# First-stage projections in split parts: three single-pass products, three unit buffers

## The chip, the cores and the metric

One core of a Trainium2 chip runs the whole program. The metric is the device time of one execution, in microseconds (us), as the median of the runs. Engines by their names in the profile: PE is TensorE (PEld its weight loads), DVE is VectorE, ACT is ScalarE, POOL is GpSimd, SP is SyncE, which here only issues transfers. A transfer (DMA) belongs to the queue of the engine that issues it: q1 is SP's and ACT's weight loads, q10 ACT's other transfers, q0 GpSimd's.

## The reference

The program is a chain of two blocks on 512 tokens of width 1024, all in float32. The first block's first layer begins with a normalisation and one wide projection, whose columns are cut into the inputs of two attentions:

```
h = rms_norm(x, ev_mix_norm[i]) @ ev_w_in[i]
(q, k_c, v_c, k_s, v_s, k_w, v_w, gates, c_q, c_kv, k_rope) = jnp.split(h, split_at, axis=-1)
```

x has 512 rows, ev_w_in is 1024 by 1720: q has 512 columns, the six k and v parts 128 each, gates 24, c_q 256, c_kv 128, k_rope 32. Behind it come the compression of k_c and v_c, a sparse and a latent attention, feed-forward layers, a mixture of experts, and the second block. The change touches this first projection alone.

## The kernel before

Everything is written by hand for five engines that wait for each other by semaphores. Each engine has one program; the order of the work is the order in which its program is written. A matrix product writes one of 8 PSUM banks, which `claim` gives out in turn: the engine that reads a bank "drains" it, and a new claim of the same bank waits for that.

**Weights** go through a ring of 5 slots of 1 MB in SBUF. `take_slot` (L617) and `chunk` put a load on a list; SP's program walks that list in order (`load`, L1526), and before it loads a slot again it waits for the release that the user of the slot has noted. A load may have several parts, and its user waits for all of them.

**Two ways to multiply.** In full precision, TensorE multiplies float32 directly (`fmajor` L829, `fmajor_by`, and the product at L1046); the profile shows two records for each such matmul. The other way, which the later stages use, has both operands as a high part (rounded to TensorE's shorter float type) and a low part (the rest): `matmul3` (L652) makes three passes, high by high, high by low, low by high. The weights are parted by GpSimd in units of 128 x 512 (`split`, L2182): it waits for the load, waits for the buffer of the unit to come free, makes the high part (L2193) and then the low part (L2195). There are 6 unit buffers. `fmajor3` (L670) multiplies from two units, and releases the first in the middle of the product. The inputs x of such a stage are parted by ACT (high) and DVE (low, L2592).

**The first stage.** ACT normalises x; TensorE turns it in 8 pieces of 128 tokens by 512 features (L874); DVE copies each piece out of its bank with the gain into `xnT` (`gain`, L2598). When the last piece is drained, TensorE starts. `normed` (L883) runs over the groups q0 to q3, ks, kw, cq, ckv, kc, and then the latent heads: for each group `mm1` (L1013) makes its products, and one group later a small product makes the mean of squares (L900), from which ACT and DVE finish the group (L1748 to L1763, L2645). By group, the products of the projection are: q0 to q3 one each; ks: two for the compression inputs ("cz"), one for ks; kw: the values "vs" (4 token blocks by 256 columns, L1046) and kw; cq two; ckv one for gates and rotary key ("kr", 56 columns) and one for ckv. Then kc, the compression products (L1068), begins. The weights are 7 loads: two of 4 x 128 rows by 512 columns for q, one for cz, two for ks, vs and kw, one for cq, one (in two parts) for kr and ckv.

**What runs beside it.** Behind q1, TensorE multiplies a small table (L1030); ACT copies it and issues one store of 8 rows, each written 128 times (t_skew, L1800), 2.5 MB in all; ACT reads it back, skewed, in group ckv (L1806). GpSimd, behind its wait for the tables (`tables_in`, L2217), parts the finished heads q0 to q3, ks, kw as they come (`part_heads`, L2220): high part (L2227), low part (L2229), two stores to DRAM (L2232). It has two buffers for this, so a head waits until the stores of the head before the last have landed. When TensorE has filled the bank of ckv, GpSimd loads the heads back (L2255, L2241), over the memory of `xnT` and `x_hi`, which is the same. SP loads x, two chunks of weights, the constants (the tables), then the other chunks.

Of the kernel before, what the change touches and what calls it, by code (L numbers as in the profile page):

```python
# [59 lines left out]
UNITS = 6  # L60
ROUND = 12582912.0
# [82 lines left out]
def build(nc, A, out, upto=99):  # L144
    ctx = ExitStack()
    with ctx:
# [118 lines left out]
        unit_buf = unit_r[:, :].rearrange("p (u a n) -> p u a n", u=UNITS, a=2)  # L265
        unscaled = region(21504, 2, T)
# [324 lines left out]
        def _(pe):  # L591
# [44 lines left out]
            def split_chunk(stage, *parts, order=(0, 1, 2, 3)):  # L636

                slot = take_slot(parts, False)
                size = max(p[0] + p[1] * p[2] for p in parts)
                mine = []  # L640
                for a in order[0:size // UNIT]:
                    mine.append(len(units))
                    units.append([stage, ring[:, slot * SLOT + a * UNIT:slot * SLOT + (a + 1) * UNIT],
                                  (slot_landed[slot], landed[slot]), None])
                chunks[-1][2] = (S("units_split"), len(units))
                return mine

            def unit(n):
                pe.wait_ge(S("units_split"), n + 1)
                return unit_buf[:, n % UNITS, 0, :], unit_buf[:, n % UNITS, 1, :]  # L650

# [361 lines left out]
            def mm1(g):  # L1013
                name = g["name"]
                key = ("g1", name, "raw", 0)
                if name[0] == "q":
                    t0 = int(name[1])
                    if t0 == 0:
                        mm1.q = WideRows(W_in[:, 0:512])
                    fmajor_by(key, lambda k: mm1.q(k)[:, P * t0:P * t0 + P])  # L1020
                    if t0 == 3:
                        mm1.q.release(key)
# [10 lines left out]
                elif name == "ks":  # L1033

                    w = chunk((0, KD, 256, W_in[:, 512:768]))
                    fmajor(("cz", 0), w, 256, 0, P)
                    fmajor(("cz", 1), w, 256, P, P, release=True)
                    mm1.kv = WideRows(W_in[:, 768:1280])
                    fmajor_by(key, lambda k: mm1.kv(k)[:, 0:P])
                elif name == "kw":  # L1040

                    for t in range(NT):
                        ps = claim(("vs", t))
                        for k in range(KD):
                            both = mm1.kv(k).rearrange("p (b a n) -> p b a n", b=2, a=2)[:, :, 1, :]
                            ins = pe.matmul(ps[:, 0:256], xnT[:, k, t * P:(t + 1) * P], both, start=k == 0, stop=k == KD - 1)  # L1046
                        fill(ins, ("vs", t))
                    fmajor_by(key, lambda k: mm1.kv(k)[:, 2 * P:3 * P])
                    mm1.kv.release(key)
                elif name == "cq":  # L1050
                    w = chunk((0, KD, 256, W_in[:, 1304:1560]))
                    fmajor(key, w, 256, 0, P)
                    fmajor(("g1", name, "raw", 1), w, 256, P, P, release=True)
                elif name == "ckv":
                    w = chunk((0, KD, 160, W_in[:, 1560:1720], 184), (160, KD, 24, W_in[:, 1280:1304], 184))
                    ps = claim(("kr",))
                    fill(fmajor(None, w, 184, P, 56, rows_at=64, reuse=ps), ("kr",))
                    fmajor(key, w, 184, 0, P, release=True)
# [560 lines left out]
        def _(act):  # L1619
# [173 lines left out]
            def pre1(g):  # L1793
# [25 lines left out]
                elif g["name"] == "kc":  # L1819
                    act.wait_ge(S("rowbuf_clear"), 3)  # L1820
                    ps = wait_filled(act, ("kr",))
                    act.activation(krT[64:96, :], ps[64:96, :], ACT.Copy)
                    drain(act.activation(krT[96:120, :], ps[96:120, :], ACT.Sigmoid), ("kr",))
# [344 lines left out]
        def _(pool):  # L2168
# [13 lines left out]
            def split(stage, most=None):  # L2182

                while split_n[0] < len(units) and units[split_n[0]][0] == stage and most != 0:
                    n = split_n[0]
                    split_n[0] += 1
                    most = None if most is None else most - 1
                    _, raw, loaded, _ = units[n]
                    pool.wait_ge(*loaded)
                    if n >= UNITS:  # L2190
                        pool.wait_ge(*units[n - UNITS][3])
                    hi, lo = unit_buf[:, n % UNITS, 0, :], unit_buf[:, n % UNITS, 1, :]
# [349 lines left out]
        def _(dve):  # L2542
# [40 lines left out]
            def gain(s, t, half):  # L2583
# [12 lines left out]
                else:  # L2596
                    g = vcol(name, g0 + 4 * half, 4).unsqueeze(2).broadcast_to([P, 4, P])
                    drain(dve.tensor_tensor(xnT[:, 4 * half:4 * half + 4, t * P:(t + 1) * P],  # L2598
                                            ps[:, :].rearrange("p (k q) -> p k q", k=4), g, ALU.mult), key)
# [672 lines left out]
```

## Time and profile before

| what | us |
|---|---|
| median of three runs (lowest, highest) | 2764.03 (2761.84, 2764.39) |
| the profiled execution: own time | 2766.07 |
| the profiled execution: span in the profile | 2764.3 |
| TensorE busy in the span | 2668.6 |
| GpSimd busy in the span | 1609.5 |
| DVE busy in the span | 1164.6 |

The own time of an execution is a little longer than the span, which runs from the first to the last instruction. Times in views are microseconds from the start of the span. A timeline merges like instructions that follow each other into one row with their count; the part in brackets is the idle time of the engine before the row, and what ended it. A merged row's duration runs from its first start to its last end, and ends of matmuls overlap the next start, so a pace is read from starts.

### The profile page before, as it was taken

To read this page: it belongs to the slowest core of one execution; us is meant where nothing else is said; L and a number is where in the kernel's file an instruction comes from. 1 tells how busy PE (TensorE), PEld (TensorE's weight loads), DVE (VectorE), ACT (ScalarE), POOL (GpSimd) and SP (SyncE) were. 2 spreads that over 40 slices of the span, in tenths; PEclk is the share of its full clock that TensorE was granted. 3 is DMA by queue.
4 is the path that set the end of the run, shared out by engine and by line. 5 is a ranking of instruction groups with operands and counts; after the bars stand their busy time and mean duration, and the time that the engine had idled before them with its cause. 6 is when DMAs were issued, how large, how long until landed. Compare 5 with 4: busy or idle time off the path is not lost.

```text
span 2764.3 us, 36674 instructions
## 1 busy us (share of the span) xinstructions
PE 2668.6 (97%) x13787; PEld 2142.2 (77%) x13787; DVE 1164.6 (42%) x2147; ACT 766.2 (28%) x1812; POOL 1609.5 (58%) x1778
## 2 busy tenths in 40 slices
PE   7999899999999899999999899899999998999999
PEld 3536578888888799999989576788888876788887
DVE  1156623213256323222243626557165347365372
ACT  2256621001110223232322414522022226421120
POOL 2235477777777431524362353578788662688785
PEclk9999999999999999999999999999999999999999
DMA  6741033233433399989899522433332312533331
GB/s 190 177 107 31 1 89 95 84 107 103 140 117 91 109 265 280 276 267 299 251 282 286 190 62 76 119 92 99 99 100 69 100 46 102 139 92 95 100 100 42
DMA packets 449183, 371.06 MB, mean 134 GB/s; under 512 B 16926, under 2 KB 388327, under 8 KB 448362
## 3 DMA queue, kind: packets, MB, share of 16 engines
q1 hardware_dynamic: 429504, 321.62, 39.4%
q0 software_dynamic: 12240, 33.00, 4.0%
q10 hardware_dynamic: 7258, 14.03, 2.1%
q8 instruction: 113, 1.85, 0.3%
q14 instruction: 68, 0.56, 0.1%
HBM read 335.59 MB, written 32.41 MB: 133 GB/s over the span
## 4 chain that ended last, share of the span: by engine, by line
PE 90%; DVE 4%; issue 2%; ACT 2%; DMA 1%; POOL 1%; ACTq 0%; DVEq 0%; SPq 0%; POOLq 0%
PE bank L654 19%; PE bank L656 19%; PE bank L655 19%; PE bank L836 15%; PE bank L848 2%; PE bank L1268 1%; PE bank L1252 1%; PE bank L931 1%; PE bank L1269 1%; PE bank L1270 1%; PE bank L900 1%; PE bank L948 1%; PE bank L957 1%; PE bank L914 1%; PE bank L717 1%
## 5 line engine op out<-in xcount | busy, mean ns | idle before, releaser
L2195 POOL TENSOR_TENSOR unit_parts<-ring,unit_parts 128x512 fp32r<-128x512 f32 x580 | 807.8, 1393 | 48.4
L2193 POOL TENSOR_SCALAR unit_parts<-ring 128x512 fp32r<-128x512 f32 x580 | 427.3, 737 | 359.6 <-PE bank L656 323.5
L654 PE MATMUL bank<-x_hi,unit_parts 128*128 128x512 f32 x1408 | 553.2, 393 | 0.8 <-issue 0.8
L656 PE MATMUL bank<-x_hi,unit_parts 128*128 128x512 f32 x1408 | 548.4, 389 | 0.0
L655 PE MATMUL bank<-x_lo,unit_parts 128*128 128x512 f32 x1408 | 548.0, 389 | 0.0
L836 PE MATMUL bank<-arena,ring 128*128 128x160 f32 x2816 | 384.8, 299 | 0.8 <-ACT arena L1902 0.8
L836 PEld LDWEIGHTS bank<-arena,ring 128*128 128x128 f32 x2816 | 383.4, 190 | 1.8 <-ACT arena L1902 1.0
L654 PE MATMUL bank<-unit_parts,hid_parts 128*128 128x512 f32 x784 | 307.9, 393 | 2.4 <-DVE hid_parts L2724 1.8
L654 PEld LDWEIGHTS bank<-x_hi,unit_parts 128*128 128x128 f32 x1408 | 264.5, 188 | 57.8 <-issue 2.8
L656 PEld LDWEIGHTS bank<-x_hi,unit_parts 128*128 128x128 f32 x1408 | 264.3, 188 | 55.6
L655 PEld LDWEIGHTS bank<-x_lo,unit_parts 128*128 128x128 f32 x1408 | 264.5, 188 | 54.3 <-issue 1.0
L655 PE MATMUL bank<-unit_parts,hid_parts 128*128 128x512 f32 x784 | 305.2, 389 | 0.0
L656 PE MATMUL bank<-unit_parts,hid_parts 128*128 128x512 f32 x776 | 302.3, 390 | 0.0
L2154 ACT ACTIVATE arena<-arena,vec 128x512 f32<-128x512 f32 x88 | 71.9, 817 | 464.4 <-DVE arena L3222 464.4
L2735 DVE TENSOR_TENSOR x<-bank,x 128x512 f32<-128x512 f32 x80 | 55.2, 691 | 331.7 <-PE bank L656 331.7
L2789 DVE TENSOR_TENSOR arena<-bank,arena 128x160 f32<-128x160 f32 x88 | 28.6, 324 | 359.7 <-PE bank L836 352.2
L654 PEld LDWEIGHTS bank<-unit_parts,hid_parts 128*128 128x128 f32 x784 | 147.2, 188 | 33.6 <-issue 3.9
L655 PEld LDWEIGHTS bank<-unit_parts,hid_parts 128*128 128x128 f32 x784 | 147.3, 188 | 30.4 <-issue 0.5
L656 PEld LDWEIGHTS bank<-unit_parts,hid_parts 128*128 128x128 f32 x776 | 145.7, 188 | 30.7
L2994 DVE TENSOR_TENSOR ring_lo<-ring,down_hi 128x1024 fp32r<-128x1024 f32 x88 | 111.5, 1300 | 51.5 <-ACT down_hi L1917 31.7
L3226 DVE SCALAR_TENSOR_TENSOR arena<-arena,vec 128x511 f32<-128x511 f32 x88 | 79.0, 898 | 77.9 <-ACT arena L2154 77.9
L1917 ACT ACTIVATE down_hi<-ring 128x1024 fp32r<-128x1024 f32 x88 | 92.7, 1060 | 66.9 <-PE bank L1270 52.5
(398 smaller groups left out, 3602.6 us busy)
## 6 DMA issues: line engine op xcount, KB each, us to landing
ring<-in_moe_w_gate SPq DMA_DIRECT2D x88, 512.0 KB, 6.6
ring<-in_moe_w_up SPq DMA_DIRECT2D x88, 512.0 KB, 7.4
ring<-in_w_up SPq DMA_DIRECT2D x88, 512.0 KB, 5.1
ring<-in_moe_w_down SPq DMA_DIRECT2D x40, 1024.0 KB, 5.7
ring<-in_w_down SPq DMA_DIRECT2D x16, 1024.0 KB, 5.0
ring<-in_od_w_in SPq DMA_DIRECT2D x24, 512.0 KB, 4.5
ring<-in_ffn_w_gate SPq DMA_DIRECT2D x22, 512.0 KB, 4.0
ring<-in_ffn_w_up SPq DMA_DIRECT2D x22, 512.0 KB, 5.3
```

The costliest lines, as they stand in the source:

```text
L654: pe.matmul(ps, a[0], b[0], start=start, stop=False)
L655: pe.matmul(ps, a[0], b[1], start=False, stop=False)
L656: return pe.matmul(ps, a[1], b[0], start=False, stop=stop)
L836: ins = pe.matmul(ps[rows_at:rows_at + m, 0:n], w[:, k * width + at:k * width + at + m], src[:, k, :], start=k == 0, stop=k == KD - 1)
L848: ins = pe.matmul(ps[:, :], weights(k), xnT[:, k, :], start=k == 0, stop=k == KD - 1)
L1917: act.activation(down_hi[:, n % DOWN_HI, :], raw, ACT.Copy).then_inc(S("down_rounded"), 1)
L2154: act.activation(acc[:, 2 * a + n % 2, :], unscaled[:, a, :], ACT.Identity, scale=vcol("conv_w_2", 132 * l + 88 + f), bias=vcol("conv_b_2" ...
L2193: pool.tensor_scalar(hi, raw, 1.0, 1.0, ALU.mult, ALU.mult).then_inc(S("units_rounded"), 1)
L2195: pool.tensor_tensor(lo, raw, hi.bitcast(F32), ALU.subtract).then_inc(S("units_split"), 1)
L2735: drain(dve.tensor_tensor(xs, ps[:, :], xs, ALU.add), key)
L2994: dve.tensor_tensor(lo, raw, down_hi[:, n % DOWN_HI, :].bitcast(F32), ALU.subtract)\
L3226: link(dve.scalar_tensor_tensor(out=o[:, 1:T], in0=b[:, 0:T - 1], scalar=vcol("conv_w_2", 132 * l + 44 + f), in1=o[:, 1:T], op0=ALU.mult, ...
```

## The change

The first stage's products become split products. DVE writes the high part of each turned piece into `x_hi` and four low parts into `x_lo` (`gain`). The weights are loaded by columns of 128 (512-byte rows), so that a load of two parts is four units of four 128 x 128 blocks; there are now 9 loads: q0 and q1, q2 and q3, cz, ks, vs (its two column blocks side by side), kw, cq, kr, ckv. The units, 28 in all, get three buffers of their own (two in `hid_parts`, one at the start of `unit_parts`); the later stages keep their six, and their first unit waits for the last use of the third buffer. A slot of the ring is now free when its units are parted, not when the products have read it. GpSimd parts 8 units (all of q) ahead of head q0, four behind each of the heads q0 to q3, and the last four behind head ks. The product of kr fills rows 0 to 55 of its bank instead of 64 to 119.

```
+FIRST_UNITS = 3
...
+        first_buf = [part.rearrange("p (a n) -> p a n", a=2) for part in
+                     (hid_r[:, 9216:10240], hid_r[:, 10240:11264], unit_r[:, 0:2 * UNIT])]
+        def unit_before(n):
+            if units[n][0] == "first":
+                return units[n - FIRST_UNITS][3] if n >= FIRST_UNITS else None
+            at = n - first_units()
+            if at == 0:
+                return units[max(m for m in range(n) if m % FIRST_UNITS == 2)][3]
+            return units[n - UNITS][3] if at >= UNITS else None
...
             def mm1(g):
+                columns = lambda c0: (KD, P, W_in[:, c0:c0 + P])
                 if name[0] == "q":
                     t0 = int(name[1])
-                    if t0 == 0:
-                        mm1.q = WideRows(W_in[:, 0:512])
-                    fmajor_by(key, lambda k: mm1.q(k)[:, P * t0:P * t0 + P])
-                    if t0 == 3:
-                        mm1.q.release(key)
+                    if t0 % 2 == 0:
+                        mm1.us = split_chunk("first", (0, *columns(P * t0)), (KD * P, *columns(P * t0 + P)))
+                    fmajor3(key, mm1.us[2 * (t0 % 2):2 * (t0 % 2) + 2])
...
-                    w = chunk((0, KD, 256, W_in[:, 512:768]))
-                    fmajor(("cz", 0), w, 256, 0, P)
-                    fmajor(("cz", 1), w, 256, P, P, release=True)
-                    mm1.kv = WideRows(W_in[:, 768:1280])
-                    fmajor_by(key, lambda k: mm1.kv(k)[:, 0:P])
+                    us = split_chunk("first", (0, *columns(512)), (KD * P, *columns(640)))
+                    fmajor3(("cz", 0), us[0:2])
+                    fmajor3(("cz", 1), us[2:4])
+                    fmajor3(key, split_chunk("first", (0, *columns(768))))
...
+                    us = split_chunk("first", (0, KD, P, W_in[:, 896:1024], 2 * P), (P, KD, P, W_in[:, 1152:1280], 2 * P))
+                    ps = [claim(("vs", t)) for t in range(NT)]
+                    for k in range(KD):
+                        hi, lo = unit(us[k // 2])
+                        both = slice(k % 2 * 256, k % 2 * 256 + 256)
+                        for t in range(NT):
+                            tk = slice(t * P, (t + 1) * P)
+                            ins = matmul3(ps[t][:, 0:256], (x_hi[:, k, tk], x_lo[:, k, tk]), (hi[:, both], lo[:, both]),
+                                          k == 0, k == KD - 1)
...
+                    fmajor3(key, split_chunk("first", (0, *columns(1024))))
...
+                    us = split_chunk("first", (0, *columns(1304)), (KD * P, *columns(1432)))
+                    fmajor3(key, us[0:2])
+                    fmajor3(("g1", name, "raw", 1), us[2:4])
...
+                    us = split_chunk("first", (0, KD, 32, W_in[:, 1688:1720], P), (32, KD, 24, W_in[:, 1280:1304], P))
+                    fmajor3(("kr",), us)
+                    fmajor3(key, split_chunk("first", (0, *columns(1560))))
...
                     pool.wait_ge(*loaded)
-                    if n >= UNITS:
-                        pool.wait_ge(*units[n - UNITS][3])
+                    if unit_before(n):
+                        pool.wait_ge(*unit_before(n))
...
+            split("first", 8)
             for th in range(4):
                 wait_drained(pool, ("g1", f"q{th}", "raw", 0))
                 part_heads(qT[:, th, :], th * T, T)
+                split("first", 4)
             for at, name, src in ((4 * T, "ks", ksT), (5 * T, "kw", kwT)):
                 wait_drained(pool, ("g1", name, "raw", 0))
                 part_heads(src, at, T)
+                split("first")
...
                     g = vcol(name, g0 + 4 * half, 4).unsqueeze(2).broadcast_to([P, 4, P])
+                    if s == "od_ffn":
+                        drain(dve.tensor_tensor(xnT[where], raw, g, ALU.mult), key)
+                        return
+                    link(dve.tensor_tensor(x_hi[where], raw, g, ALU.mult))
+                    for k in range(4):
+                        one = (slice(None), 4 * half + k, where[2])
+                        ins = dve.scalar_tensor_tensor(out=x_lo[one], in0=raw[:, k, :], scalar=vcol(name, g0 + 4 * half + k),
+                                                       in1=x_hi[one].bitcast(F32), op0=ALU.mult, op1=ALU.subtract)
+                    drain(ins, key)
```

## Rows read from the trace of the kernel before

**Rows 1.** The page: busy time by engine, and the chain that ended last.

```profile
PE 2668.6 (97%) x13787; PEld 2142.2 (77%) x13787; DVE 1164.6 (42%) x2147; ACT 766.2 (28%) x1812; POOL 1609.5 (58%) x1778
...
PE 90%; DVE 4%; issue 2%; ACT 2%; DMA 1%; POOL 1%; ACTq 0%; DVEq 0%; SPq 0%; POOLq 0%
```

**Rows 2.** Timeline of TensorE: start us, duration us, line, operation, operands, count.

```profile
22.15 14.00 PE L848 MATMUL bank<-xnT,ring 128*128 128x512 f32 x32 [0.94 <-DVE xnT L2598]
...
35.99 0.60 PE L1003 MATMUL bank<-cst,arena 128*128 128x128 f32 x4
...
99.71 15.67 PE L836 MATMUL bank<-xnT,ring 128*128 128x512 f32 x32 [2.44 <-DVE arena L2645]
...
130.14 1.88 PE L900 MATMUL bank<-arena,cst 128*128 128x512 f32 x4
...
131.85 14.40 PE L1068 MATMUL bank<-arena,ring 128*128 128x62 f32 x128
...
151.09 3.02 PE L1111 MATMUL bank<-arena,ring 128*96 128x512 f32 x4
```

**Rows 3.** Windows: stretch, busy time by engine, granted clock, DMA share, GB/s.

```profile
100.00:104.00 4.00, 4.00 (x6) 1.50 (x5) 0.00 (x0) 0.00 (x0) 2.67 (x4) 0.58 1.03 293
...
104.00:106.00 2.00, 2.00 (x6) 0.96 (x5) 0.00 (x0) 0.00 (x0) 0.00 (x0) 0.99 1.01 307
...
430.00:480.00 50.00, 50.00 (x222) 41.40 (x222) 17.33 (x20) 5.77 (x10) 38.07 (x37) 1.00 0.37 106
```

**Rows 4.** Timeline of DVE at the start, and of its low parts in a later stage.

```profile
16.45 1.47 DVE L2598 TENSOR_TENSOR xnT<-bank,vec 128x512 f32<-128x512 f32 x2 [0.64 <-PE bank L874]
...
381.26 4.23 DVE L2592 SCALAR_TENSOR_TENSOR x_lo<-bank,vec,x_hi 128x128 fp32r<-128x128 f32 x16 [6.50 <-ACT x_hi L1724]
```

**Rows 5.** Timeline of TensorE in a split stage: first and last of 57 passes.

```profile
419.61 0.39 PE L654 MATMUL bank<-x_hi,unit_parts 128*128 128x512 f32 x1
...
432.31 0.39 PE L656 MATMUL bank<-x_hi,unit_parts 128*128 128x512 f32 x1
```

**Rows 6.** Timeline of GpSimd: heads of the first stage, a unit of a later one.

```profile
41.67 0.61 POOL L2227 TENSOR_SCALAR unit_parts<-arena 128x512 fp32r<-128x512 f32 x1 [30.23 <-DVE arena L2645]
...
43.93 1.19 POOL L2232 DMA_DIRECT2D head_parts<-unit_parts  x2 [0.30 <-POOL unit_parts L2229]
...
71.92 0.61 POOL L2227 TENSOR_SCALAR unit_parts<-arena 128x512 fp32r<-128x512 f32 x1 [19.65 <-DMA head_parts<-unit_parts]
...
130.60 2.48 POOL L2255 DMA_DIRECT2D x_hi<-head_parts  x4 [8.28 <-PE bank L836]
...
344.44 0.62 POOL L2193 TENSOR_SCALAR unit_parts<-ring 128x512 fp32r<-128x512 f32 x1
...
345.14 1.27 POOL L2195 TENSOR_TENSOR unit_parts<-ring,unit_parts 128x512 fp32r<-128x512 f32 x1
```

**Rows 7.** Timelines of the issuing queues of ACT and SP.

```profile
38.41 0.30 ACTq L1800 DMA_DIRECT2D t_skew<-arena  x1
...
3.75 1.15 SPq L1611 DMA_DIRECT2D cst<-in_constants  x1
...
53.44 0.37 SPq L1539 DMA_DIRECT2D ring<-in_ev_w_in  x1
```

**Rows 8.** Transfers: name, queue, count, KB each, median us from issue to landing.

```profile
cst<-in_constants SPq DMA_DIRECT2D x1, 2074.5 KB, 18.1
...
ring<-in_ev_w_in SPq DMA_DIRECT2D x1, 1024.0 KB, 44.1
...
ring<-in_mla_w_uq SPq DMA_DIRECT2D x1, 768.0 KB, 14.2
```

**Rows 9.** Queues: packets, MB, share of 16 engines; 75 to 90 us, then 97 to 99.

```profile
q10 hardware_dynamic: 275, 0.70, 40.3%
...
q1 hardware_dynamic: 275, 0.28, 5.8%
...
q10 hardware_dynamic: 7, 0.01, 2.2%
```

More of the change, by code:

```diff
@@ L265, in build, with unit_parts, first_units @@
         unit_buf = unit_r[:, :].rearrange("p (u a n) -> p u a n", u=UNITS, a=2)
+        first_buf = [part.rearrange("p (a n) -> p a n", a=2) for part in
+                     (hid_r[:, 9216:10240], hid_r[:, 10240:11264], unit_r[:, 0:2 * UNIT])]
+        def unit_parts(n):
+            if units[n][0] == "first":
+                buf = first_buf[n % FIRST_UNITS]
+            else:
+                buf = unit_buf[:, (n - first_units()) % UNITS]
+            return buf[:, 0, :], buf[:, 1, :]
+        def first_units():
+            return sum(u[0] == "first" for u in units)
+        def unit_before(n):
+            if units[n][0] == "first":
+                return units[n - FIRST_UNITS][3] if n >= FIRST_UNITS else None
[3 more added lines that the diff above has]
+            return units[n - UNITS][3] if at >= UNITS else None
         unscaled = region(21504, 2, T)
@@ L638, in split_chunk @@
                 slot = take_slot(parts, False)
-                size = max(p[0] + p[1] * p[2] for p in parts)
+                size = max(p[1] * p[4] if len(p) > 4 else p[0] + p[1] * p[2] for p in parts)
                 mine = []
@@ L649, in unit @@
                 pe.wait_ge(S("units_split"), n + 1)
-                return unit_buf[:, n % UNITS, 0, :], unit_buf[:, n % UNITS, 1, :]
+                return unit_parts(n)
             def matmul3(ps, a, b, start, stop):
@@ L1033, in mm1 @@
                 elif name == "ks":
-                    w = chunk((0, KD, 256, W_in[:, 512:768]))
-                    fmajor(("cz", 0), w, 256, 0, P)
-                    fmajor(("cz", 1), w, 256, P, P, release=True)
-                    mm1.kv = WideRows(W_in[:, 768:1280])
-                    fmajor_by(key, lambda k: mm1.kv(k)[:, 0:P])
-                elif name == "kw":
[L1042 to L1049, printed above, removed]
+                    us = split_chunk("first", (0, *columns(512)), (KD * P, *columns(640)))
@@ new lines, in mm1 @@
+                    fmajor3(("cz", 0), us[0:2])
+                    fmajor3(("cz", 1), us[2:4])
+                    fmajor3(key, split_chunk("first", (0, *columns(768))))
+                elif name == "kw":
+                    us = split_chunk("first", (0, KD, P, W_in[:, 896:1024], 2 * P), (P, KD, P, W_in[:, 1152:1280], 2 * P))
[7 more added lines that the diff above has]
+                                          k == 0, k == KD - 1)
+                            if k == KD - 1:
+                                fill(ins, ("vs", t))
+                        if k == KD - 1:
+                            units[us[3]][3] = filled_sem(("vs", NT - 1))
+                        elif k % 2:
+                            release_rows(ins, us[k // 2])
+                    fmajor3(key, split_chunk("first", (0, *columns(1024))))
@@ L1821, in pre1 @@
                     ps = wait_filled(act, ("kr",))
-                    act.activation(krT[64:96, :], ps[64:96, :], ACT.Copy)
-                    drain(act.activation(krT[96:120, :], ps[96:120, :], ACT.Sigmoid), ("kr",))
+                    act.activation(krT[64:96, :], ps[0:32, :], ACT.Copy)
+                    drain(act.activation(krT[96:120, :], ps[32:56, :], ACT.Sigmoid), ("kr",))
                     for kv in range(2):
@@ L2189, in split @@
                     pool.wait_ge(*loaded)
-                    if n >= UNITS:
-                        pool.wait_ge(*units[n - UNITS][3])
-                    hi, lo = unit_buf[:, n % UNITS, 0, :], unit_buf[:, n % UNITS, 1, :]
+                    if unit_before(n):
+                        pool.wait_ge(*unit_before(n))
+                    hi, lo = unit_parts(n)
                     pool.tensor_scalar(hi, raw, 1.0, 1.0, ALU.mult, ALU.mult).then_inc(S("units_rounded"), 1)
@@ L2597, in gain @@
                     g = vcol(name, g0 + 4 * half, 4).unsqueeze(2).broadcast_to([P, 4, P])
-                    drain(dve.tensor_tensor(xnT[:, 4 * half:4 * half + 4, t * P:(t + 1) * P],
-                                            ps[:, :].rearrange("p (k q) -> p k q", k=4), g, ALU.mult), key)
+                    where = (slice(None), slice(4 * half, 4 * half + 4), slice(t * P, (t + 1) * P))
+                    raw = ps[:, :].rearrange("p (k q) -> p k q", k=4)
+                    if s == "od_ffn":
[7 more added lines that the diff above has]
+                    drain(ins, key)
             def norm_stage(s):
```

7 lines of the change are left out of this document (removed).

## The prediction

> **What bounds the kernel now.** I read the page first. TensorE is busy for 97% of the span and carries 90% of the chain that ended last [rows 1], so the change is worth what it does to TensorE's time in the first stage, and everything behind is shifted as a block. The change touches only the stretch up to the compression products at 131.85 us. Next came TensorE's timeline of it [rows 2]: query products from 22.15 us, cq from 99.71, compression from 131.85. A product of 8 full-precision steps of 512 columns takes 6.9 us (two of them from 22.15 to 35.99). The reader should see one idle gap, 2.44 us ahead of cq. The windows around it show its price: from 100 to 104 us the granted clock is 0.58, then full again [rows 3]; it is half for most of that time. So 4 us lost 0.42 x 4 = 1.7 us. I call this **a dip** and charge it wherever TensorE sits idle for 2.4 us or more. Last came the queues and transfers [rows 7 to 9], which say what the stage's weights wait for.
>
> **The products.** A split product makes three passes where one full-precision matmul stood. In a stage that already works so, 56 passes lie between 419.61 and 432.31 [rows 5]: 0.227 us each, 24 a product, 5.44 us instead of 6.9. The values product (96 passes of 256 columns, between ks and kw) has no row; a pass lies between half of 0.227 and the whole, 10.9 to 21.8 us, against some 14 before (its 64 records of half the columns at half of 0.43). The compression products, 62 columns wide, make 128 records in 14.40 us, 0.113 each [rows 2], which excludes a floor far above half; I take 0.12, 11.5 us. From the queries to kw there are 8 products of 6.9 and the values, 69.2 before, and 8 x 5.44 + 11.5 = 55.0 after; behind, cq (2), kr and ckv are 4 products, 27.6 before and 21.8 after. Alone this would save **20.0 us**. Four terms stand against it.
>
> **DVE at the start.** Before, DVE turns each of 8 banks with one operation (two in 1.47 us, [rows 4]), and TensorE starts when the last is done. Now a bank takes that operation (0.70), a wait for its own result, and four operations of 128x128 for the low part. Sixteen of exactly this kind took 4.23 us elsewhere [rows 4]: 0.26 each. The wait has no row on DVE; GpSimd's like it, between the two operations of a unit, is 0.08 [rows 6]. A bank is 0.70 + 0.08 + 4 x 0.26 = 1.82 us; 8 of them from 16.45 end at 31.0, and TensorE starts there instead of at 22.15. Bounds: without the waits 30.4; twice the pitch on the four would be 39, but the row is of this very operation, so I keep 33 as the upper end. TensorE will have been idle since about 21, so a dip follows: the second query product ends at 31.0 + 1.7 + 10.9 = 43.6 instead of 36.0.
>
> **GpSimd.** Its first split stands behind its wait for the tables, issued on SP's queue at 3.75 [rows 7], landed 18.1 us later [rows 8], at 21.9. The 2 MB of weights that lie ahead of them now come in rows of 512 bytes; the stage that loads such rows moves 106 GB/s at a share of 0.37 [rows 3], 286 GB/s at full share, so 2 MB take 7.3 us; before they took a part of that. I take 2 us more, tables at 24; 7.3 would be 29. A unit takes 1.97 us (344.44 to 346.41, [rows 6]), so the three buffers are full by 30, hidden behind DVE. From then on a unit feeds 2.72 us of TensorE, and a head costs GpSimd 3.45 us (41.67 to 45.12, its two DMA issues included, [rows 6]). Four units and a head are 11.3 us against TensorE's 10.9 and a mean product's 0.86 (two in 1.71, 130.14 to 131.85, [rows 2]): level, so GpSimd's work costs nothing while its waits are short. One is not: head 2 may be split only when head 0 has been written out. Before, that write was issued at 43.93 and GpSimd got on at 71.92 [rows 6], 28 us later. Now it is issued at about 55 and done by 83. Unit 16, in the middle of the values, stands behind head 2 on GpSimd: ready at 83 + 3.45 + 1.97 = 88, wanted at 82 (43.6 + 5 products 27.2 + half the values 5.8 + some 5 of mean and table products). That stops TensorE for up to 6 us with a dip, but ahead of a longer wait.
>
> **The cq weights.** This term decides. After the second query product ACT issues the store of the bias table, at 38.41 [rows 7], 2.3 us behind it. Its last packets are seen behind 97 us [rows 9], 60 us after the issue. While it runs, the weight queue (q1) advances one for one with it (q10): 275 packets each from 75 to 90 us [rows 9]. The load of the cq weights, issued at 53.44 [rows 7], landed after 44.1 us [rows 8], at 97.5, as the store ended. That was just in time. Now the store is issued at 43.6 + 2.3 = 45.9 and ends at about **106**. The cq load goes into the ring slot that the last query units free; unit 7 is split at about 51 (its buffer comes free in the middle of the third query product), so the load is again behind the store, and has 2048 rows of 512 bytes instead of 1024 of 1 KB: twice the packets to bring through. One for one it can't finish before the store; what is left (half of 1 MB at 286 GB/s is 1.8 us) lands at about 108. After a split of 2 us and a hand-over TensorE starts cq at **110.5** instead of 99.71: 10.8 later. The 14.2 us saved in the products between are gone in this wait. SP's queue is in order: kr, ckv and the first compression weights stand behind cq, but are wanted only from 122 on.
>
> **From cq to compression.** Before, 32.14 us with a dip. Now 21.8 for four products, 2.6 for three mean products, 1.7 for the dip: 26.1. Units 24 to 27 and head ks (3.45) hide behind cq's 10.9. Compression starts at 136.6: **+4.8**.
>
> **Behind it.** GpSimd's loads of the query parts were issued at 130.60 [rows 6], 1.3 us before compression; they wait for the last head's write, and that head is now split only behind unit 27, so they come at about its start. The mla_w_uq weights took 14.2 us [rows 8] and are wanted at 151.09 [rows 2], 19.2 us into the stage. Query loads that stand closer ahead of them make them late by 0 to 4 us; I take **+1**. The ring turns two chunks further; no row prices that, and I take 0, 1 either way.
>
> **Sum.** +4.8 + 1 = **+5.8 us**. The profiled execution took 2766.07 us with a span of 2764.3, 2.0 above the median of three runs, 2764.03; on the median the sum is **2770**, on an execution like the profiled one 2772. The forecast's own range: DVE 2 later, the mla weights 3 later, the store 3 shorter, the cq rest 2 shorter: 2765 to 2776.
>
> **Rivals.**
> *The cq weights come in time* (not slower). If the load gets more than one packet for one of the store's, TensorE bounds the stage. It spent 77.6 us from 22.15 to 99.71, 69.2 in products; 55.0 + 8.4 + 1.7 from 31.0 puts cq at 96.1 and compression at 122.2: 9.6 faster, 2754.4; with the wait at unit 16 and its dip (5 in sum) 4.6 faster, 2759.4. It decides if the load lands before 94 to 99. Against it: 275 to 275. The Trainium skill, DMA: Bandwidth & Descriptors, "Queues, rings and completion order", says that an engine drains a whole packet of a ring, typically 9 to 17 descriptors and up to 64, before it turns to the next. By that a turn could carry many 512-byte rows, and this rival's time would be the result; the trace's one for one speaks against it. Chance 0.15.
> *Head 0's write ends only with the store* (much slower). It holds GpSimd at head 2 until 106; unit 16 is ready at 111, half the values, kw, a mean product (12.1) and a dip follow, cq at 125, compression at 149 to 151: +18, 2782. The 28 us of before speak against it. Chance 0.08.
> *The change does less than it says*: passes slower than 0.227 while GpSimd works beside them. At 0.25 the four products behind cq take 24 us: 2.2 more, 2772. Chance 0.07.
> The forecast has 0.65; 0.05 is left for what I don't see.
>
> **How the numbers follow.** About 0.2% (5.5 us) is what a measurement of this kernel can tell from no change: 2758.5 to 2769.5 counts as the same. The forecast's range lies on both sides; of its 0.65, 0.37 is slower and 0.28 the same. The first rival gives 0.07 faster, 0.08 same; the other two 0.11 slower, 0.04 same; the rest 0.02, 0.01, 0.02. In sum faster 0.09, same 0.41, slower 0.50. The range of 8 in 10 takes in the forecast's and reaches to the first rival's upper end: 2760 to 2777.
>
> **What would show it.** Queries start at 30 to 33 us, the granted clock near half; the store's issue near 46; the cq load lands at 106 to 109; TensorE's longest idle time ends with cq's first pass, released by GpSimd's split; compression at 135 to 139. If cq starts before 100, the cq term is wrong and the first rival holds. If the long wait lies in the values, GpSimd's heads bound the stage.

## The result, and the profile after

The changed kernel takes **2805.24 us** (median; 2798.91 to 2810.59), the kernel before 2764.21 beside it: a ratio of 1.0146, 95% interval 1.0116 to 1.0177. That is 41 us slower, where the prediction had 6 us and a range that ended at 2777. The profiled execution took 2810.55 us with a span of 2808.7, 44.4 us above the span of before.

The page after, its line of busy time and its chain, answers to [rows 1]:

```profile
PE 2663.5 (95%) x13915; PEld 2171.9 (77%) x13915; DVE 1175.4 (42%) x2179; ACT 765.7 (27%) x1812; POOL 1662.0 (59%) x1834
...
PE 87%; DVE 4%; issue 3%; DMA 2%; ACT 2%; POOL 1%; another core or an unknown queue 0%; ACTq 0%; DVEq 0%; POOLq 0%
```

TensorE is busy 5 us less than before and the span is 44 us longer: the time went into waits. First the stage that the change rewrites. TensorE's timeline after, against [rows 2] (start, duration, line, operation, operands, count, idle time before and its releaser):

```profile
29.48 0.79 PE L679 MATMUL bank<-x_hi,hid_parts 128*128 128x512 f32 x1 [8.34 <-DVE x_lo L2639]
...
43.23 0.60 PE L1028 MATMUL bank<-cst,arena 128*128 128x128 f32 x4
...
46.13 0.39 PE L680 MATMUL bank<-x_lo,hid_parts 128*128 128x512 f32 x1
...
51.15 0.39 PE L681 MATMUL bank<-x_hi,unit_parts 128*128 128x512 f32 x1
...
78.41 0.36 PE L679 MATMUL bank<-unit_parts,x_hi 128*128 128x256 f32 x1 [2.51 <-issue]
...
91.37 0.28 PE L681 MATMUL bank<-unit_parts,x_lo 128*128 128x256 f32 x1
...
109.50 0.76 PE L679 MATMUL bank<-x_hi,unit_parts 128*128 128x512 f32 x1 [11.53 <-POOL unit_parts L2225]
...
136.00 14.40 PE L1098 MATMUL bank<-arena,ring 128*128 128x62 f32 x128
...
174.00 1.07 PE L939 MATMUL bank<-arena,cst 96*96 96x512 f32 x2 [2.90 <-DVE arena L2687]
```

The reader should see that this is the forecast, nearly row by row: queries at 29.48, cq at 109.50 behind 11.5 us of idle time, compression at 136.00, 4.15 later than before. The waits of GpSimd and the queues behind them, against [rows 6, 9]: GpSimd's timeline, then ACT's issue of the store, then the packets of the weight queue (q1) and the store's queue (q10) from 75 to 90 us and of the store's from 104 to 107.

```profile
23.58 0.61 POOL L2223 TENSOR_SCALAR hid_parts<-ring 128x512 fp32r<-128x512 f32 x1 [12.15 <-DMA cst<-in_constants]
...
80.08 0.62 POOL L2257 TENSOR_SCALAR unit_parts<-arena 128x512 fp32r<-128x512 f32 x1 [5.22 <-DMA head_parts<-unit_parts]
...
107.40 0.61 POOL L2223 TENSOR_SCALAR unit_parts<-ring 128x512 fp32r<-128x512 f32 x1 [11.56 <-DMA ring<-in_ev_w_in]
...
167.90 2.36 POOL L2299 DMA_DIRECT2D hid_parts<-head_parts  x4 [5.43 <-DMA head_parts<-unit_parts]
```

```profile
45.65 0.30 ACTq L1830 DMA_DIRECT2D t_skew<-arena  x1
```

```profile
q10 hardware_dynamic: 273, 0.70, 39.6%
...
q1 hardware_dynamic: 273, 0.14, 3.9%
...
q10 hardware_dynamic: 3, 0.00, 0.1%
```

The store is issued at 45.65 us and its last packets pass behind 104, as [rows 7, 9] had it before, 7 us later.

Windows of the stretches in which TensorE starts again, against [rows 3]: the granted clock is at the lower of its two levels (1.2 of 2.4 GHz), 0.50, from 29 to 35 us and from 109 to 113.

```profile
29.00:35.00 6.00, 5.52 (x13) 4.37 (x14) 0.42 (x2) 0.00 (x0) 0.41 (x1) 0.50 0.25 64
...
109.00:113.00 4.00, 3.50 (x8) 2.81 (x9) 0.00 (x0) 0.00 (x0) 3.83 (x5) 0.50 1.07 342
```

The stage hands over 6.3 us late (attention's first matmul starts at 219.64, before at 213.3), and so far the sum held. The other 38 us lie where the change has no line. When the starts of the same matmuls in the two traces are compared, the lag is 6.3 us at 1000 us, 12 at 1570, 30 at 1770 and 44.5 from 2361 on. The two large jumps have the same place: the output stage that ends each layer of the second block. There attention holds two of the ring's five slots (3 and 4) until its last product, and SyncE moves the state's outputs about in 32 small transfers, which ACT's gelu and then the glu product wait for. SyncE's issues there in the kernel before:

```profile
1721.25 0.43 SPq L1539 DMA_DIRECT2D ring<-in_w_out  x1
1721.73 0.51 SPq L1539 DMA_DIRECT2D ring<-in_ssm_w_glu  x1
1722.28 0.47 SPq L1539 DMA_DIRECT2D ring<-in_w_out  x1
1736.29 29.10 SPq L1586 DMA_DIRECT2D arena<-arena  x32
1765.44 1.13 SPq L1539 DMA_DIRECT2D ring<-in_w_out  x2
```

and after:

```profile
1733.91 0.43 SPq L1569 DMA_DIRECT2D ring<-in_w_out  x1
1770.12 0.38 SPq L1569 DMA_DIRECT2D ring<-in_ssm_w_glu  x1
1770.54 0.83 SPq L1569 DMA_DIRECT2D ring<-in_w_out  x1
1771.42 21.27 SPq L1616 DMA_DIRECT2D arena<-arena  x32
1792.72 1.13 SPq L1569 DMA_DIRECT2D ring<-in_w_out  x2
```

The lines of code are the same; the slots, by the program's numbers, are not. Before, the three loads went into slots 0, 1 and 2 and were issued within 1.5 us; the moves followed when their data was ready. The changed kernel makes nine loads in the first stage where seven were, so the loads behind it sit two slots further round. Here the first falls into slot 2 and the second, the glu weights, into slot 3, which attention holds. SyncE issues in the order of its program: it waits 36 us for that slot, and the moves stand behind it. With the lag of 12 us their first would have gone out at about 1748; it goes out at 1771.42. What they make late is in the waits of ACT and GpSimd from 1730 to 1802 (us in total, times, longest), and in TensorE's timeline at the glu product in the two layers:

```profile
ACT arena L2160 <- DMA arena<-arena: 20.5, 2, 11.0
...
POOL unit_parts L2223 <- DMA ring<-in_w_out: 17.3, 2, 12.2
```

```profile
1794.61 6.39 PE L1523 MATMUL bank<-arena,ring 128*128 128x512 f32 x8 [15.87 <-issue]
...
2399.94 5.80 PE L1523 MATMUL bank<-arena,ring 128*128 128x512 f32 x8 [14.22 <-issue]
```

The profile names no releaser for these two waits; by the program the product waits for the gelu, and the gelu for the moves. In the kernel before, TensorE's idle time at the two places is 1.19 and 1.74 us:

```profile
1767.31 3.67 PE L1493 MATMUL bank<-arena,ring 128*128 128x512 f32 x8 [1.19 <-issue]
...
2357.57 3.67 PE L1493 MATMUL bank<-arena,ring 128*128 128x512 f32 x8 [1.74 <-issue]
```

The second block turns through three slots only while attention holds the other two, and by the program's numbers its second layer's output stage begins at slot 1. There the third load is the one that waits, again 36 us, with the moves behind it:

```profile
2340.41 0.51 SPq L1569 DMA_DIRECT2D ring<-in_ssm_w_glu  x1
2377.09 0.37 SPq L1569 DMA_DIRECT2D ring<-in_w_out  x1
2377.51 20.51 SPq L1616 DMA_DIRECT2D arena<-arena  x32
```

So 14.7 and 12.5 us are idle time. The rest of each jump is the clock: the product itself takes 6.39 and 5.80 us instead of 3.67, since TensorE, idle for 16 us, starts again at the lower level (granted clock 0.50 from 1785 to 1800 in the windows).

### The profile page after: what moved, and what is told of

It reads as the page before. It is cut to its first block, busy times and chain, and to the rows that moved or that the text cites. A ratio compares the mean times of both kernels' runs of the same rounds, so it can differ in the third digit from the quotient of the medians.

```text
span 2808.7 us, 37059 instructions
## 1 busy us (share of the span) xinstructions
PE 2663.5 (95%) x13915; PEld 2171.9 (77%) x13915; DVE 1175.4 (42%) x2179; ACT 765.7 (27%) x1812; POOL 1662.0 (59%) x1834
## 4 chain that ended last, share of the span: by engine, by line
PE 87%; DVE 4%; issue 3%; DMA 2%; ACT 2%; POOL 1%; another core or an unknown queue 0%; ACTq 0%; DVEq 0%; POOLq 0%
PE bank L679 19%; PE bank L681 19%; PE bank L680 19%; PE bank L861 13%; PE bank L1298 1%; PE bank L1282 1%; DMA head_parts<-unit_parts 1%; PE bank L956 1%; PE bank L1299 1%; PE bank L1300 1%; PE bank L925 1%; PE bank L973 1%; PE bank L982 1%; PE bank L939 1%; PE bank L742 1%
## 5 line engine op out<-in xcount | busy, mean ns | idle before, releaser
L2225 POOL TENSOR_TENSOR unit_parts<-ring,unit_parts 128x512 fp32r<-128x512 f32 x589 | 818.5, 1390 | 49.2
L2223 POOL TENSOR_SCALAR unit_parts<-ring 128x512 fp32r<-128x512 f32 x589 | 434.2, 737 | 408.0 <-PE bank L681 332.3
L679 PE MATMUL bank<-x_hi,unit_parts 128*128 128x512 f32 x1436 | 566.1, 394 | 12.3 <-POOL unit_parts L2225 11.5
L681 PE MATMUL bank<-x_hi,unit_parts 128*128 128x512 f32 x1436 | 560.5, 390 | 0.0
L680 PE MATMUL bank<-x_lo,unit_parts 128*128 128x512 f32 x1436 | 560.1, 390 | 0.0
L679 PEld LDWEIGHTS bank<-x_hi,unit_parts 128*128 128x128 f32 x1436 | 270.5, 188 | 71.1 <-issue 15.4
L680 PEld LDWEIGHTS bank<-x_lo,unit_parts 128*128 128x128 f32 x1436 | 270.4, 188 | 56.3 <-issue 1.2
L681 PEld LDWEIGHTS bank<-x_hi,unit_parts 128*128 128x128 f32 x1436 | 270.1, 188 | 56.3
```

The lines of the kernel that those rows point to most:

```text
L679: pe.matmul(ps, a[0], b[0], start=start, stop=False)
L680: pe.matmul(ps, a[0], b[1], start=False, stop=False)
L681: return pe.matmul(ps, a[1], b[0], start=False, stop=stop)
```

## The experiments

The theory after this reading: **the ring's phase**. A load that falls on a held slot stops SyncE, and the moves behind it come late. The rivals: something else that the change leaves behind (its unit buffers, a shifted clock), or a phase that costs in any place but the written one. For the wait of the cq weights, the theory is the prediction's (the store shares the queues with them); its rival is the slot that they wait for.

**rot_back**: all of the change, and the ring turned by three more, so that from the first output projection on every load has its old slot.

```
+            slot_at[0] = (slot_at[0] + 3) % SLOTS
             tmajor3("out1", "out1", KD, ...
```

> The changed kernel with the ring turned three slots further at the first output projection, so that every later load of weights lands in the slot that it had in the kernel before; the first stage stays as changed. Theory (the rise is mostly the ring's phase: with it turned by two, the load of the glu weights in the second block's output stage is queued in a slot that attention still holds, and the moves behind it on SyncE come late): only the first stage's lag of 6.3 us is left, 2770.5 us, within 2767 and 2774. Rival (something else that the change leaves behind, such as the unit buffers' new turn or the later position of the clock): the phase changes nothing, 2798 to 2811.

Measured: 2767.27 us, ratio 1.0013 (0.9996 to 1.0030), before 2764.06 on that chip. One line of bookkeeping takes back 38 of the 41 us. The theory held. That the remaining 3 us are less than the first stage's lag fits its profile, in which the lag shrinks from 4.7 at 220 us to 0.1 at 352 us, in a stretch where the granted clock is below full in both traces at different places.

**rot_only**: none of the change, and the ring turned by two at the same line of the kernel before.

```
+            slot_at[0] = (slot_at[0] + 2) % SLOTS
             tmajor3("out1", "out1", KD, ...
```

> The kernel before, with nothing of the change but the ring turned two slots further at the first output projection. Theory (ring's phase): the first stage stays at 0, the expert stage loses some 6 us and the two output stages of the second block lose 15 to 17 us each, 2764 + 38 = 2802 us, within 2796 and 2806. Rival (the phase is harmless): 2764 within 3.

Measured: 2794.66 us, 1.0112 (1.0084 to 1.0141), 31 us slower. The phase alone, without a single new instruction of the change, makes most of the loss. It is 7 less than expected. Matmul by matmul against the trace of before, this run is 4.8 us ahead by 352 us (the granted clock is 1.00 in it from 300 to 360 us, in the trace of before 0.91 to 0.95) and 6.1 by 947; then it loses 2.3 by 1534, 17.6 more by 1770 and 14.9 in the second layer. The two output stages repeat, the 6 us of the expert stage do not.

**fix_reset**: all of the change, and the ring always set back to slot 0 when an output stage of the second block begins. The kernel before has that line, but only for a ring that stands at 3 or beyond, which is where it stood.

```
-                if slot_at[0] >= SLOTS - HELD_SLOTS:
-                    slot_at[0] = 0
+                slot_at[0] = 0
```

> The changed kernel, with one line altered: at the start of each output stage of the second block the ring is set back to slot 0 whatever its position, so that the three loads ahead of the moves go to the three slots that attention does not hold. Theory (held slot): the lags of 17 and 16 us at the two output stages go, the expert stage's 6 us stay: 2764 + 6.3 + 5.7 = 2776 us, within 2772 and 2780. Rival 1 (the phase acts in the expert stage alone and the output stages only pass on a lag): 2798 to 2811. Rival 2 (the moves are late for another reason): the same, with the transfer of the moves still waited for by 10 to 20 us.

Measured: 2772.82 us, 1.0033 (1.0018 to 1.0049). 32 of the 41 us lie in the two output stages. Against rot_back 5.5 us are left, which is what the expert stage lost in the trace of after; the two intervals overlap, and in this run's profile that loss is a stretch at the lower clock (0.50 from 1560 to 1570), which the profile of after doesn't show there. What the phase does in the expert stage I leave open.

**moves_first**: all of the change, phase two, nothing set back; only the moves are issued behind the first load instead of behind the third. The load into the held slot goes out no sooner: it now stands behind the moves.

```
-                y_moves.append((len(chunks) + SLOTS - HELD_SLOTS, l))
+                y_moves.append((len(chunks) + 1, l))
```

> The changed kernel, with the moves of the two output stages put on SyncE after the first load of weights instead of after the third, so that they no longer stand behind a load that waits for a held slot; that load itself (the glu weights in the first layer) still waits. Theory (the moves behind the waiting load are what costs): the arena moves are in time, most of the 32 us go, and what the glu weights and the output weights still cost is a few us: 2777 us, within 2770 and 2784. Rival (the glu weights and output weights in held slots cost as much by themselves): 2790 to 2805.

Measured: 2774.90 us, 1.0026 (1.0013 to 1.0040). This tells the two possible victims apart. SyncE's issues from 1725 to 1790 in this run:

```profile
1732.61 0.43 SPq L1569 DMA_DIRECT2D ring<-in_w_out  x1
1747.64 29.02 SPq L1616 DMA_DIRECT2D arena<-arena  x32
1776.70 0.58 SPq L1569 DMA_DIRECT2D ring<-in_ssm_w_glu  x1
1777.33 1.57 SPq L1569 DMA_DIRECT2D ring<-in_w_out  x3
```

The glu weights are issued as late as in the slow kernel, and cost 2.3 us (the waits of TensorE, below, with ACT's and GpSimd's). GpSimd still waits 10.8 us for the output weights. The moves are in time, and 30 us are back: what costs is not the waiting load but the work queued behind it.

```profile
PE bank L1523 <- DMA ring<-in_ssm_w_glu: 2.3, 1, 2.3
...
ACT arena L2160 <- DMA arena<-arena: 5.8, 1, 5.8
...
POOL unit_parts L2223 <- DMA ring<-in_w_out: 10.8, 1, 10.8
```

**rot_one and rot_three**: the kernel before with the ring turned by one, and by three. They test whether the theory can say which phase costs, and how much. By the program the ring stands at 1 and then at 3 at the two output stages with a turn by one, at 3 both times with a turn by three.

```
+            slot_at[0] = (slot_at[0] + 1) % SLOTS      (rot_one; + 3 in rot_three)
             tmajor3("out1", "out1", KD, ...
```

> The kernel before with the ring turned one slot further at the first output projection. By the program the ring then stands at slot 1 when the first layer's output stage begins, so that the third load there falls on a held slot, and at 3, set back to 0, when the second layer's begins. Theory (held slot ahead of the moves): the first layer loses some 14 us, the second nothing: 2778 us, within 2771 and 2784. Rival (any turn away from the phase the kernel was written with costs, by how far): both layers lose, 2785 to 2800. Rival 2 (a turn by two is special): 2764 within 3.

> The kernel before with the ring turned three slots further at the first output projection. By the program the ring stands at 3, set back to 0, at both output stages of the second block. Theory (held slot): no loss there; what the phase does in the expert stage may be seen, 2764 us, within 2760 and 2769. Rival (any turn away costs): 2780 to 2810.

Measured: rot_one 2781.78 us, 1.0062 (1.0040 to 1.0083); rot_three 2761.07 us, 0.9984 (0.9970 to 0.9997), with 2766.12 before on that chip. One layer lost, then none, as worked out from the slot numbers; "any turn costs" fell. In rot_one's profile the third load, which falls on the held slot, goes out at 1752.58 us and the moves at 1752.99, against 1736.29 before; the glu product waits 13.9 us in the first layer. That a turn by three is a little faster than none was not foreseen.

**seven_loads**: the change with seven loads again, so that no phase moves.

```
-                    fmajor3(key, split_chunk("first", (0, *columns(768))))
+                    mm1.us = split_chunk("first", (0, *columns(768)), (KD * P, *columns(1024)))
+                    fmajor3(key, mm1.us[0:2])
...
+                    fmajor3(key, mm1.us[2:4])
                     us = split_chunk("first", (0, KD, P, W_in[:, 896:1024], 2 * P), ...
...
-                    us = split_chunk("first", (0, KD, 32, W_in[:, 1688:1720], P), (32, KD, 24, W_in[:, 1280:1304], P))
-                    fmajor3(("kr",), us)
-                    fmajor3(key, split_chunk("first", (0, *columns(1560))))
+                    us = split_chunk("first", (0, KD, 32, W_in[:, 1688:1720], P), (32, KD, 24, W_in[:, 1280:1304], P),
+                                     (KD * P, *columns(1560)))
+                    fmajor3(("kr",), us[0:2])
+                    fmajor3(key, us[2:4])
```

> The changed kernel with its nine loads made seven again: the weights of ks and kw share a load, and those of kr and ckv; the product kw comes ahead of vs. The ring's phase is then that of the kernel before without any line that turns it, and the cq weights go to slot 0, free once unit 3 is split at about 38 us, before the bias rows' store is issued at 45.9. Theory (phase, and cq weights that wait for slot and store): no wait of 11 us of GpSimd for the cq weights, the products end 8 to 10 us earlier than in the changed kernel, 2764 + 6.3 - 9 = 2761 us, within 2756 and 2768. Rival 1 (the cq weights are late whatever their slot, as the store takes the queues): 2770. Rival 2 (the phase is not the cause): 2790 to 2811.

Measured: 2764.98 us, 0.9997 (0.9980 to 1.0014): the kernel before, no more and no less. The phase is settled a third way. The first stage did as expected up to cq: no wait of GpSimd for its weights, cq at 101.84 us, the last mean products 5.5 us ahead of before at 130 us (rot_back: 3.6 behind). By 171 us that lead is down to 0.9 us: TensorE waits 2.05 us for DVE at a rotary product (0.64 before), and the granted clock is 0.73 from 140 to 150 us and 0.83 from 160 to 170. The lead is not lost by necessity: in the profile of seven_wide, below, which has the same loads and a short store, a lead of 5.7 us at the same place is still 5.3 at 171 us, and in that of rot_back_wide 7.9 us become 8.9. Through which wait the long store takes it was not tried.

**rot_back_wide**: rot_back, and the bias rows' store spread. The small matmul gets 16 copies of its 8 weight columns, so the 8 rows come out 16 times on 128 partitions, and the store reads 128 partitions 8 times instead of 8 partitions 128 times. The bytes and their places are the same.

```
-        relb = region(18048, 8)
+        relb = region(18048, P)
...
-            pool.dma_start(relb[0:32, :], A["rel_bias"])
+            pool.dma_start(relb[0:32, :].rearrange("p (a h) -> p a h", h=HN), A["rel_bias"].unsqueeze(1).broadcast_to([32, P // HN, HN]))
...
-                    act.dma_start(t5_dram.rearrange("(p h n) -> h p n", p=P, h=HN),
-                                  t5rows[0:HN, :].unsqueeze(1).broadcast_to([HN, P, REV]))
+                    act.dma_start(t5_dram.rearrange("(r q n) -> q r n", r=HN, q=P),
+                                  t5rows.unsqueeze(1).broadcast_to([P, HN, REV]))
```

> The changed kernel with the ring turned back, as in the run of that name, and with the bias rows put on all 128 partitions by the matmul (16 copies of the 8 rows), so that their store goes out from 128 partitions and not from 8; as many bytes are written to the same places. Theory (the cq weights are late because the store's packets share the queues with them until 106 us): the store ends at some 75 to 85 us, the wait of 11 us of GpSimd for the cq weights shrinks to under 3 us, and the compression products start 8 to 10 us earlier; the whole is 2767 - 8 = 2759 us, within 2754 and 2766. Rival 1 (the cq weights wait for the ring's slot, not for the store): the wait stays, 2767. Rival 2 (the time gained is lost again at the next late transfer): the wait goes, and the time stays at 2764 to 2768.

Measured: 2755.43 us, 0.9969 (0.9952 to 0.9986), 12 us faster than rot_back and 11 faster than before. The store's row among the transfers from 40 to 110 us (KB, us from issue to landing), and its queue's packets:

```profile
q10 hardware_dynamic: 1040, 2.62, 10.5%
...
t_skew<-arena ACTq DMA_DIRECT2D x1, 2560.0 KB, 8.8
```

The same window of rot_back, where the profile gives the store no landing time:

```profile
q10 hardware_dynamic: 1032, 2.62, 33.5%
...
t_skew<-arena ACTq DMA_DIRECT2D x1, 2560.0 KB
```

The store takes 8.8 us instead of some 60. TensorE starts cq at 99.46 us, released by DVE after 2.35 us, not by GpSimd's weights after 11.69:

```profile
99.46 0.50 PE L679 MATMUL bank<-x_hi,unit_parts 128*128 128x512 f32 x1 [2.35 <-DVE arena L2688]
...
123.95 14.40 PE L1098 MATMUL bank<-arena,ring 128*128 128x62 f32 x128
```

Compression starts at 123.95 instead of 135.48. SyncE issues the cq load at 50.45 us in rot_back and at 50.11 here, so the slot came free at the same time in both: the cq weights were late because of the store, and the slot is not what they waited for.

**before_wide, seven_wide, wide_three, seven_wide_three**: the wide store in the kernel before and in the one with seven loads, and both versions of the change with the ring at phase three.

> The kernel before with nothing but the bias rows' store from 128 partitions. There the cq weights are waited for by 2.4 us only, while the later loads and the head parts share the queues with the store. If the store costs time only where the change made the cq weights wait behind it: 2764 us, within 2761 and 2766. If it slows the transfers of the whole first stage (head parts, compression weights): 2755 to 2760.

> The changed kernel with seven loads, as in the run of that name, and the bias rows' store from 128 partitions. There the cq weights already come in time without it. If the store mattered through the cq weights alone: as without it, 2765 us, within 2762 and 2768. If the store's packets also slowed the head parts and the later weights, on which the seven loads gave their gain back between 140 and 170 us: 2755 us, within 2750 and 2760.

> The changed kernel with the wide store and with the ring turned one slot further, which together with the change's own two makes three. The turn by three gave the kernel before some 4 us; if that adds to what the wide store gives the changed kernel (2755): 2751 us, within 2746 and 2756. If it was that phase's luck in one kernel only: 2755 to 2760. Held slots are no issue at either phase.

> Seven loads, the wide store, and the ring turned by three. If all three add up: 2750 us, within 2744 and 2756. If seven loads bring nothing beyond the wide store: as the kernel with the wide store and the turn by three, within 3 us.

Measured, with 2766.29 before on that chip: before_wide 2764.97 (0.9991, 0.9977 to 1.0005), seven_wide 2760.03 (0.9978, 0.9966 to 0.9990), **wide_three 2755.33 (0.9958, 0.9944 to 0.9971)**, seven_wide_three 2761.01 (0.9987, 0.9973 to 1.0001). The wide store brings the kernel before nothing that can be measured: there the long store ended just as the weights were wanted. It is worth something only where the products got shorter: 12 us with nine loads, 5 with seven. Seven loads are some 5 us worse than nine once the store is out of the way (2760.03 and 2761.01 against 2755.43 and 2755.33; at phase three the intervals part, at the old phase they overlap): in seven_wide's profile the products reach cq at 101.71 us, in wide_three's at 98.92. Phase three adds nothing measurable to the wide store (2755.33 against 2755.43, in two sets of runs whose before stood at 2766), and with seven loads it adds nothing either; the gains do not add up to the 2751 and 2750 us that were put down for that case. wide_three, the change with one more line of phase and a wide store, is 0.42% ahead of the kernel before, and rot_back_wide is as fast.

## Why the prediction was wrong

**The step that failed** is one sentence: "The ring turns two chunks further; no row prices that, and I take 0, 1 either way". It measured **+31 us** by itself (rot_only) and 38 in the changed kernel (after against rot_back). The rows were there: SyncE's issues at 1721 to 1765 us and the program's slot numbers. I read the queue of SyncE in the first stage alone, and costed the phase as if every slot were alike. In each layer of the second block two of them are held until attention's last product, and the output stage there relies on where the ring stands. The lag is not a shift of everything behind, as the first paragraph of the prediction assumed.

The other terms, each against its measurement:

- **Products.** 22 passes take 5.02 us from 46.13 to 51.15, 0.228 each (taken 0.227). The values' 96 passes take 13.0 us from 78.41 to 91.37 (taken 11.5, bounds 10.9 to 21.8). The price was right; the 1.5 us are a dip that the sum did not have, behind the 2.51 us of idle time ahead of them (granted clock 0.50 from 80 to 82 us).
- **DVE at the start.** Banks follow each other at 1.77 us (taken 1.82); queries at 29.48 (taken 31.0, part of which is that this execution's first bank came 1.2 us earlier). The rows of DVE, against [rows 4]:

```profile
15.26 0.69 DVE L2636 TENSOR_TENSOR x_hi<-bank,vec 128x512 fp32r<-128x512 f32 x1 [0.64 <-PE bank L899]
15.99 1.12 DVE L2639 SCALAR_TENSOR_TENSOR x_lo<-bank,vec,x_hi 128x128 fp32r<-128x128 f32 x4
17.03 0.68 DVE L2636 TENSOR_TENSOR x_hi<-bank,vec 128x512 fp32r<-128x512 f32 x1
```

- **The dip.** It came, and was larger: the clock is at its lower level from 29.5 to 35.2 us, 13 passes at 0.43 instead of 0.23, 2.6 us against 1.7 taken. The small table products start at 43.23 (43.6 for the second query's end).
- **GpSimd.** Tables in use at 23.58 (24); unit 1.93 us (1.97); head 2 at 80.08 behind head 0's write (83). Right. The wait feared at unit 16, inside the values, did not come.
- **The cq weights.** Store issued at 45.65 (45.9); GpSimd starts cq at 107.40 (landing at 108); TensorE at 109.50 (110.5); 273 packets against 273. Right in place, mechanism and size, and rot_back_wide shows the cause by taking it away.
- **Behind it.** +2.15 us between compression and attention, +1 taken. The place was another: the mla_w_uq weights are in time, and TensorE waits 2.90 us at 174.00 for a rotary product, which DVE delays as it waits 4.5 us for GpSimd, whose queue holds the last head's write (5.43 us at 167.90, 3.79 before).

So the first stage was forecast at +5.8 and measured at +6.3 in this execution. The nearness is partly luck: compression came 0.6 us earlier than forecast, and the stretch behind it cost 1.15 more, through another wait. With the same first stage, attention starts 4.2 us late in rot_back's profile and 7.2 in that of moves_first. The range's terms add up to 2765 to 2775, not 2776; nothing hangs on that. Of the rivals, "the cq weights come in time" did not happen, nor the other two; none of them had the ring's phase.

The changed kernel's four runs stand at 2799 and 2811, two each. Why they fall into two groups was not tried.

## What to carry to other kernels

A ring of buffers has a phase, and a change in the number of loads moves it for all that follows. Before costing that at nothing, list the places where slots are not alike (held, reserved or reset) and what is queued on the loading engine behind a load that may have to wait there. Where a schedule relies on a phase, set it (one line here, worth 32 us), or put the urgent transfers ahead of the load that can wait. And a saving in front of a late transfer is worth nothing until that transfer is moved: the shorter products paid 11 us only with the ring set right and together with the wide store, which alone paid nothing.

## What the runs showed of the hardware

A store of 2560 KB took some 60 us when it read 8 partitions 128 times each and 8.8 us when it read 128 partitions 8 times, with as many packets (1032 and 1040 in the window). From their shares of the 16 engines' 70 us, a packet took 0.36 us in the one and 0.11 us in the other, an estimate. The Trainium skill, DMA: Bandwidth & Descriptors, "Why a DMA increments its semaphore by 16 and not by 1", says that a transfer runs on the largest number of DMA engines, up to 16, that divides the slowest dimension of both its sides: 8 for the one form, 16 for the other. The traces agree: beside the 1024 packets of 2560 bytes stand 8 of 4 bytes in the one window and 16 in the other. By that alone the store would be twice as fast; the runs show nearly seven times, and the packet times say that the other part is the packet itself. Why the packet is slower was not tried: the wide form reads from other partitions, and it also writes its rows in another order.

Each long idle time of TensorE (8.3, 11.5 and 15.9 us) was followed by a stretch at the granted clock of 0.50, after the last of them with a product of 6.39 us instead of 3.67. Each of these waits cost its own length and 2 to 3 us more.
